# Gate fold in another PSUM bank, and the wide expert pass with its first units written once

### What is the reference?

```python
def swiglu(h, w_gate, w_up, w_down):
    return (jax.nn.silu(h @ w_gate) * (h @ w_up)) @ w_down

def moe_swiglu(h, w_router, w_gate, w_up, w_down):
    ...
    for e in range(N_EXPERTS):      # 8; w_gate[e], w_up[e]: 1024 x 3584, w_down[e]: 3584 x 1024
        out = out + combine[:, e:e + 1] * swiglu(t, w_gate[e], w_up[e], w_down[e])
```

### What does the change do?

The fold of the gate writes bank 1 and no longer waits for VectorE's first addition out of bank 6. In TensorE's program the branch on `j < 1` inside units 0 to 3 of the wide pass goes: a body `wide_of_first` holds these four units (`HEAD` = `RING + 1`) in the first expert's version, `wide_top` holds them in the ordinary version, and both jump to `wide_rest`, which holds units 4 to 41.

```diff
+        FOLD_BANK = 1
...
-                        act.activation(e_a[:, 0, :], ps[:, 6, :], ACT.Silu).then_inc(S["e_silu"], 1)
+                        act.activation(e_a[:, 0, :], ps[:, FOLD_BANK, :], ACT.Silu).then_inc(S["e_silu"], 1)
...
             def fold_gate(j, c):
 
                 pe.wait_ge(S["e_silu"], 2 * EC * j + (2 * c + 1))
-                if c == 0:
-                    pe.wait_ge(S["sc_add"], 4 * j + 1)
-                pe.matmul(ps[:, 6, :], kept[:, K_FOLD:K_FOLD + P], e_raw[:], start=True, stop=True).then_inc(S["e_tr"], 1)
+                pe.matmul(ps[:, FOLD_BANK, :], kept[:, K_FOLD:K_FOLD + P], e_raw[:], start=True, stop=True).then_inc(S["e_tr"], 1)
...
-            def wide_step(j, u, cls):
-
-                if is_first(j) and u <= RING:
-                    with pe.If(j < 1):
-                        wide_unit(j, u, cls, True)
-                    with pe.Else():
-                        wide_unit(j, u, cls, False)
-                else:
-                    wide_unit(j, u, cls, False)
+            def wide_step(j, u, cls, first=False):
+
+                wide_unit(j, u, cls, first)
                 if u == JOB - 1:
                     wide_out(j)
...
-            def looped(one, otherwise):
+            def looped(units, one):
 
                 j = nc.snap(at, min_val=0, max_val=LAST - 1)
                 cls, was = nc.snap(cls_r, min_val=0, max_val=3), nc.snap(was_r, min_val=0, max_val=3)
-                pe.wait_ge(S["ga_ev"], GATHERS * j + GATHERS)
-                for u in range(JOB):
+                if units[0] == 0:
+                    pe.wait_ge(S["ga_ev"], GATHERS * j + GATHERS)
+                for u in units:
                     if u == LOOK:
                         nxt = look_ahead(j)
                         closing = pe.mark_branch_hint_location(hint=other[pe.engine])
                     one(j, u, cls, was, False)
-                nc.regs_mov(was_r, cls)
-                nc.regs_mov(cls_r, nxt)
-                nc.regs_alu(at, at, 1, op=ALU.add)
-                pe.br_lt(other, 1, on_true="narrow_top", on_false=otherwise).branch_hint(closing)
+                if units[-1] == JOB - 1:
+                    nc.regs_mov(was_r, cls)
+                    nc.regs_mov(cls_r, nxt)
+                    nc.regs_alu(at, at, 1, op=ALU.add)
+                    return closing
+
+            def wide_first(j, u, cls, was, last):
+                wide_step(j, u, cls, True)
+                around(j, u, was, last)
 
             LOOK = GATHER_AT - 2
+            HEAD = RING + 1
...
-            pe.br_lt(first, 2, on_true="narrow_top", on_false="wide_top")
+            pe.br_lt(first, 2, on_true="narrow_top", on_false="wide_of_first")
+            with nc.body("wide_of_first", valid_engines=only):
+                looped(range(HEAD), wide_first)
+                pe.br("wide_rest")
             with nc.body("narrow_top", valid_engines=only):
-                looped(narrow_unit, "narrow_left")
+                closing = looped(range(JOB), narrow_unit)
+                pe.br_lt(other, 1, on_true="narrow_top", on_false="narrow_left").branch_hint(closing)
             with nc.body("narrow_left", valid_engines=only):
                 pe.br_lt(at, LAST, on_true="wide_top", on_false="passes_done")
             with nc.body("wide_top", valid_engines=only):
-                looped(wide_one, "wide_left")
+                looped(range(HEAD), wide_one)
+                pe.br("wide_rest")
+            with nc.body("wide_rest", valid_engines=only):
+                closing = looped(range(HEAD, JOB), wide_one)
+                pe.br_lt(other, 1, on_true="narrow_top", on_false="wide_left").branch_hint(closing)
```

### Where does the old version spend its time?

How to read it: one execution, slowest core, us unless ns; L and a number is a source line. 1 busy time by engine, 2 the same in 40 slices (tenths; PEclk the granted TensorE clock), 3 DMA queues, 4 the chain that set the end, 5 groups by cost and what they waited for, 6 DMA issues and landing times.

```text
span 1577.1 us, 22307 instructions
## 1 busy us (share of the span) xinstructions
PE 1459.1 (93%) x7971; PEld 1217.7 (77%) x7972; DVE 973.6 (62%) x830; ACT 839.8 (53%) x819; POOL 29.5 (2%) x35
## 2 busy tenths in 40 slices
PE   8989999999979999999898999979998998997895
PEld 6767888878657768888667999979998767776673
DVE  5544544546987899987997100011001999997897
ACT  5564544335644888776886000010003788786784
POOL 0000000000600000000000000000000000000000
PEclk9999999999978999999999899999999999998998
DMA  9431554546006899999999688758877999999994
GB/s 341 168 107 54 187 178 172 185 133 241 29 1 228 292 394 397 385 361 335 332 393 393 217 280 285 243 173 283 282 260 256 356 395 396 379 399 388 325 393 194
DMA packets 184428, 426.17 MB, mean 270 GB/s; under 512 B 8196, under 2 KB 11444, under 8 KB 184278
## 3 DMA queue, kind: packets, MB, share of 16 engines
q1 hardware_dynamic: 184278, 423.86, 74.3%
HBM read 422.77 MB, written 1.06 MB: 269 GB/s over the span
## 4 chain that ended last, share of the span: by engine, by line
PE 68%; issue 9%; ACT 9%; DVE 8%; DMA 5%; DVEq 1%; ACTq 0%; SPq 0%
PE ps L1807 19%; PE ps L1754 9%; PE ps L1760 8%; PE ps L1351 6%; PE ps L1349 6%; PE ps L1350 6%; ACT whi L494 5%; DVE wlo L846 4%; PE ps L1757 2%; DMA raw<-in_od_exp_gate_dram 2%; PE ps L1845 1%; DMA raw<-in_od_exp_down_dram 1%; PE ps L1814 1%; DVE cv L1093 1%; PE ps L1391 1%
## 5 line engine op out<-in xcount | busy, mean ns | idle before, releaser
L846 DVE TENSOR_TENSOR wlo<-raw,whi 128x2048 fp32r<-128x2048 f32 x315 | 716.1, 2289 | 200.3 <-ACT whi L494 195.1
L494 ACT CAST whi<-raw 128x2048 fp32r<-128x2048 f32 x315 | 601.3, 1912 | 258.4 <-PE ps L1351 157.5
L1754 PE MATMUL ps<-whi,g_hi 128*128 128x512 f32 x672 | 209.0, 433 | 23.7 <-ACT e_a L770 14.8
L1807 PE MATMUL ps<-g_w,raw 128*128 128x136 f32 x1680 | 209.1, 283 | 10.9 <-issue 10.9
L1807 PEld LDWEIGHTS ps<-g_w,raw 128*128 128x128 f32 x1680 | 203.9, 194 | 11.8 <-issue 11.6
L1760 PE MATMUL ps<-wlo,g_hi 128*128 128x512 f32 x672 | 185.7, 398 | 4.7 <-DVE wlo L846 4.7
L1754 PEld LDWEIGHTS ps<-whi,g_hi 128*128 128x128 f32 x672 | 124.1, 193 | 73.8 <-issue 28.1
L1760 PEld LDWEIGHTS ps<-wlo,g_hi 128*128 128x128 f32 x672 | 127.2, 190 | 37.5 <-DVE wlo L846 6.8
L1262 DVE TENSOR_TENSOR ea_w<-ps,e_a 128x1024 f32<-128x1024 f32 x14 | 17.1, 1225 | 173.6 <-PE ps L1814 173.6
L797 ACT ACTIVATE e_a<-ps 128x1024 f32<-128x1024 f32 x14 | 14.3, 1023 | 186.3 <-PE ps L1814 186.3
L1807 PE MATMUL ps<-ea_w,raw 128*128 128x136 f32 x840 | 102.0, 279 | 0.0
(11 more groups left out here) (302 smaller groups left out, 1878.5 us busy)
## 6 DMA issues: line engine op xcount, KB each, us to landing
raw<-in_od_exp_gate_dram SPq DMA_DIRECT2D x112, 1024.0 KB, 7.6
raw<-in_od_exp_up_dram SPq DMA_DIRECT2D x112, 1024.0 KB, 7.8
raw<-in_od_exp_down_dram SPq DMA_DIRECT2D x112, 1024.0 KB, 9.1
raw<-in_ev_w_in_dram SPq DMA_DIRECT2D x12, 1024.0 KB, 11.9
raw<-in_ev_ffn_gate_dram SPq DMA_DIRECT2D x11, 1024.0 KB, 5.0
raw<-in_ev_ffn_up_dram SPq DMA_DIRECT2D x11, 1024.0 KB, 5.1
raw<-in_ev_ffn_down_dram SPq DMA_DIRECT2D x11, 1024.0 KB, 4.9
raw<-in_od_w_in_dram SPq DMA_DIRECT2D x10, 1024.0 KB, 5.2
```

Of the source, the lines that this page charges most:

```text
L494: act.copy(whi[:, r, :], raw[:, s, :]).then_inc(hi_done, 1)
L846: dve.tensor_tensor(wlo[:, r, :], raw[:, s, :], whi[:, r, :].bitcast(F32), ALU.subtract).then_inc(lo_done, 1)
L1754: pe.matmul(dst, a_hi, b_hi, start=first, stop=False)
L1807: ins = pe.matmul(dst, w_, a_, start=start, stop=True, skip_group_check=True)
```

### How long did it take before?

| | |
|---|---|
| Median of 3 runs | 1585.51 us (1583.25 to 1590.85) |
| Profiled execution | 1578.98 us, its span 1577.1 us |
| Busy share of the span | TensorE 93%, VectorE 62%, ScalarE 53% |
| Mean DMA rate | 270 GB/s |
| Chain that ended last, by engine | TensorE 68%, issue 9%, ScalarE 9%, VectorE 8%, DMA 5% |
| Slices 15 to 22 of 40 (39.4 us each) | 394, 397, 385, 361, 335, 332, 393, 393 GB/s; VectorE 7 tenths to 9 or more |
| Slices 23 to 30 of 40 | 217, 280, 285, 243, 173, 283, 282, 260 GB/s; VectorE and ScalarE 0 or 1 tenth |
| Matmuls of units in full float32 from `raw` (line 1807) | 1680 on `g_w`, mean 283 ns; 840 on `ea_w`, 279 ns |
| Their products with the gate (line 1262) | 14, seven for each wide pass |
| Fold of the gate (line 1833) | 70 matmul instructions, 592 ns median |

### What was predicted before the run?

TensorE was taken to bound wide passes, loads and VectorE the 64-token ones. Wide starts 10 us and fold 3 us won, entry 2 us lost: net 11 off 1585.5, a little less kept, 1576 us, range 1567 to 1587.

### What happened to the run time?

The edit saved 0.67% of the run time.

The changed kernel takes 1572.68 us (median of 9 runs, 1564.93 to 1578.33) against 1582.37 us for the kernel before (median of 9 runs beside it, 1580.27 to 1590.85). The ratio is 0.9933, 95% interval 0.9912 to 0.9954: some 10.6 us of 1582 gone. The time lies inside the range, and the kernel is faster by more than 0.5% at the best estimate; the interval reaches down to 0.46%.

A forecast was written before the change was run, and what follows sets the result against it.

The forecast's parts named there:

- That instruction code arrives late: At the wide passes' starts: idle times and slow units, 9.6 us in the first and 8.5 in the second, are late code.
- The wide starts: Start of the two passes over 128 tokens: without long skips, 7 of 9.6 us return in the first, 3 in the second.
- the 5.53 us belongs mostly to the jump back to the top of the loop, which stays: Second wide pass, idle time before unit 0: mostly due to the loop's jump back, so only 3 of 8.5 us return.
- the slow unit: Unit 1 of the first wide pass: 6.74 us against unit 2's 3.64, counted in the 9.6 us lost to late code.
- The entry: Before the narrow loop: jumping over the first expert's wide version, now in between, may cost 2 us once.
- The fold's 3 us: Fold of the gate: its wait for VectorE's first addition goes, 12.1 us in 5 passes, of which 3 us count.
- the low parts are owed anyway: At the fold: VectorE, busy with that addition, still owes low parts TensorE awaits, so only 3 of 12.1 us count.
- The jump into the common rest: Wide pass, from either version of units 0 to 3: the jump leads to the code following it and should cost nothing.
- The forecast's way to a slower kernel: Wide starts' stalls stay, entry and rest jumps cost about 5.5 us three times, fold absorbed: 1594 us; chance of slower 0.07.

### Why the prediction came out right, with errors on both sides that cancelled

The forecast was 1576 us, range 1567 to 1587: 10 us less at the starts of the two wide passes, 3 us less for the fold of the gate, 2 us more at the entry. Measured were 1572.68 us and a ratio of 0.9933, 10.6 us less. The forecast's net of 11 us was near, from 1585.5 us; with more runs the kernel before has a median of 1582.37 us.

**The main cause.** The kernel became faster because TensorE no longer jumps over the first expert's version of units 0 to 3 at the start of each wide pass. With every branch kept and only that skipped code replaced by an empty instruction, the kernel before took 1567.23 us, ratio 0.9899: its first wide pass starts without the idle times of 2.05 and 4.49 us, and its second idles 2.52 us before unit 0 instead of 5.53.

That instruction code arrives late, as the forecast read it, is borne out by the instruction queue. In the kernel before a packet of instructions starts 2.6 to 2.7 us before the end of each of the three long idle times at the wide starts, and in the changed kernel one starts 3.1 to 3.4 us before the end of the idle times at the entry and into passes 1 and 6. Less code is fetched (132 packets before, 126 after, 124 with the skipped code emptied), and the matmuls are the same. 2.16 MB in 132 packets is 16.4 KB each. The Trainium skill says the same of the mechanism, in "Runtime: NRT & Kernel Launch", "Instruction fetch mechanics": code is fetched one after the other in blocks of 16 KiB, and a taken branch to code outside what is held has to wait for its block. The packets' size and times agree; which code a packet holds is seen in no trace here.

**The wide starts were forecast at 7 and 3 us and gave 10.1 and about 5.** In the first, all of the loss went; it went as well when only the skipped code was emptied. In the second, the step "the 5.53 us belongs mostly to the jump back to the top of the loop, which stays" was wrong in size: 3.3 us of it went with the skipped code, and 2.22 us stayed. The instruction queue fits that: two packets one after the other in the kernel before (at 1036.9 and 1040.5 us), one in the changed kernel (at 1036.9 us).

**A part of the loss was read wrongly.** The forecast took the slow unit (6.74 us instead of 3.64) for code arriving late. The granted clock in that unit was 0.50 to 0.54: after the idle time TensorE ran near 1.2 GHz, its lower level. Its matmuls were slow, not late. The sum held, because the unit was slow behind the same idle time, and both went together.

**The entry was forecast at 2 us and cost 6.6.** The body of the first expert's wide version was put between the entry and the narrow loop. TensorE idled 4.85 us before the first expert's first matmul, and its next 5 us ran at a clock of 0.50, with groups of four matmuls at 2.07 and 1.91 us instead of 1.19 and 1.10. With that body emptied, both were gone, and the kernel took 1562.20 us, ratio 0.9880. This is 8 us better than the changed kernel at the best estimate; of some 19 us won (10.6 and 8.4) the change gave 8.4 back, here and in the next point.

**A term was missing.** In the changed kernel the narrow loop's jump back idles 3.0 us into passes 1 and 6, where the kernel before had none. It is absent again with the body emptied, and the loop's jump does not cross that body, so the code's place matters. It is not all: into pass 2 the same jump back has no idle time in any kernel. Pass 0 and the pass before pass 6 are of the 64-token class and pass 1 is not, so TensorE comes to the jump by another branch; whether that decides it was not tried. In the profiled execution 3.1 us were lost on the way to pass 1's scatter, in spite of the fold's gain in that stretch. At pass 6 4.2 us were lost and 3.2 us came back by pass 7.

**The fold's 3 us are near what was measured, and the runs don't tell closer.** The wait removed was 12.1 us in five passes. The fold's edit alone gave a ratio of 0.9975 (0.9958 to 0.9992), 4 us at the best estimate, and that with 4.8 us of new idle time in unit 3 of the wide passes. On top of the emptied skips it gave 1 to 3 us, within the noise: 11.2 us of waiting for VectorE's addition went, and 8.8 us came back as waits for the activation and for the high and low parts of later units. The step behind the forecast, that the low parts are owed anyway, is what the waits show in part: they took back 3.0 us, and the largest part, 4.3 us, came back at the activation.

**The jump into the common rest costs nothing**, as forecast: in the profiled execution TensorE shows no idle time for "issue" in either wide pass apart from the 2.22 us before the second one's unit 0. The forecast's way to a slower kernel was three more stalls of 5.5 us for entering distant code. Of these one came, at the entry, with 4.85 us of idle time. Its sum was also off: three stalls of 5.5 us on 1585.5 us make 1602 us, not 1594.

So the total was met because terms of either sign were too small: 15.1 us at the wide starts (10 were forecast), 4 for the fold (3), less 8.4 for the entry and the jumps back (2), make 10.7. That these errors cancelled is luck. The terms come from single traces and from ratios whose intervals are 5 to 10 us wide, so the agreement of the sum to 0.1 us means nothing.

Three things stay open. The changed kernel's runs spread over 13.4 us, with a granted clock of 0.965 in the slowest and 0.975 in the fastest, and only one of them has a trace. Why the narrow loop's jump back stalls in one layout of the code and not in another has no measurement that moves the code alone. And emptying a skipped body both shortens the jump and moves the code behind it, so how long a skip must be to stall is not known.

### What carries over to other kernels?

Code that is never executed is not free in a program with run-time branches: look at what a taken jump passes over, and how often it is taken. Put the rare version out of the way of the frequent path, and look for a place other than between the entry and the loop for that of the first pass; emptying it there was worth 8 us, but moving it was not measured. When an engine idles for nothing that the profile shows, ask the instruction queue whether a packet starts in that time. Where a stall is some us long, look at the granted clock behind it before explaining slow matmuls, and count both into its price; and judge a wait's worth by the waits that take its place, not by its length.

### What did the hardware show that was not expected?

- Every idle time for "issue" of over 2 us at a wide start, at the entry, at a jump back of the narrow loop or within unit 3 (the next point) has a packet of the instruction queue that starts 2.2 to 3.4 us before the idle time's end.
- In the kernel before, taking out the fold's one wait and changing its bank, with all else of TensorE's program left, put two new idle times, 2.47 and 2.35 us, before the same matmul of unit 3 in both wide passes. They are absent where the skipped code is emptied. Here a shift by very little code moved a stall of over 2 us in; a difference of a few us between two kernels with long skips can be that and nothing else.
- In two of these stalls, idle times of 4.49 us and 4.85 us were each followed by a granted clock of 0.50, for the 12 and 13 matmuls that the windows behind them hold. In the first wide pass of the kernel before this made 3.1 us of the 9.6 us lost.
- The entry to the last pass idles 7.12 us for "issue" before and 6.65 us after the change: it is written out behind the loops, and TensorE jumps to it over the whole wide pass. A packet of instructions starts 4.2 us before TensorE resumes in either kernel. The change left this as it was.
